# The last scaling of an encoder block, shared out over three engines

**Profile.** How to read it: one execution, slowest core, us unless ns; L and a number is a source line. 1 busy time by engine, 2 the same in 40 slices (tenths; PEclk the granted TensorE clock), 3 DMA queues, 4 the chain that set the end, 5 groups by cost and what they waited for, 6 DMA issues and landing times.

```text
span 1625.0 us, 22106 instructions
## 1 busy us (share of the span) xinstructions
PE 1612.2 (99%) x7184; PEld 1330.5 (82%) x7184; DVE 1155.4 (71%) x1532; ACT 887.3 (55%) x1116; POOL 179.3 (11%) x373
## 2 busy tenths in 40 slices
PE   9999999999999999999999999999999999999997
PEld 7888888888888888888888888888888888888886
DVE  5687787876566576665665757676766777899886
ACT  6755555554444444444445655666566565555553
POOL 2633255252000000000000000000000000000000
PEclk9999999999999999999999999999999999999998
DMA  8967566677666766676666577777777777656563
GB/s 280 298 219 245 178 194 200 209 229 217 202 195 193 243 214 196 205 232 209 225 218 210 153 223 203 221 218 217 216 217 219 220 207 223 212 200 236 192 208 139
DMA packets 203692, 346.76 MB, mean 213 GB/s; under 512 B 28952, under 2 KB 45161, under 8 KB 203113
## 3 DMA queue, kind: packets, MB, share of 16 engines
q1 hardware_dynamic: 190281, 335.65, 65.5%
q0 software_dynamic: 10240, 9.46, 2.0%
q10 hardware_dynamic: 3104, 0.80, 0.2%
HBM read 318.02 MB, written 2.10 MB: 197 GB/s over the span
## 4 chain that ended last, share of the span: by engine, by line
PE 97%; DVE 1%; DMA 1%; POOL 0%; issue 0%; ACT 0%; SPq 0%; DVEq 0%; ACTq 0%; POOLq 0%
PE PS L2016 16%; PE PS L2018 16%; PE PS L2017 16%; PE PS L2079 6%; PE PS L2081 6%; PE PS L2080 6%; PE PS L2352 3%; PE PS L2351 3%; PE PS L2350 3%; PE PS L2235 3%; PE PS L2237 3%; PE PS L2236 3%; PE PS L2337 1%; PE PS L2336 1%; PE PS L2335 1%; PE PS L2091 1%
## 5 line engine op out<-in xcount | busy, mean ns | idle before, releaser
L1280 DVE TENSOR_TENSOR w_lo<-raw,w_hi 128x1024 fp32r<-128x1024 f32 x336 | 408.8, 1223 | 295.9 <-ACT w_hi L782 294.8
L782 ACT ACTIVATE w_hi<-raw 128x1024 fp32r<-128x1024 f32 x336 | 353.8, 1058 | 312.5 <-PE PS L2018 258.3
L2016 PE MATMUL PS<-w_hi,hT_hi 128*128 128x512 f32 x1056 | 411.8, 390 | 0.0
L2018 PE MATMUL PS<-w_hi,hT_lo 128*128 128x512 f32 x1056 | 410.9, 389 | 0.0
L2017 PE MATMUL PS<-w_lo,hT_hi 128*128 128x512 f32 x1056 | 410.8, 389 | 0.0
L2016 PEld LDWEIGHTS PS<-w_hi,hT_hi 128*128 128x128 f32 x1056 | 198.2, 188 | 43.5 <-issue 2.7
L2018 PEld LDWEIGHTS PS<-w_hi,hT_lo 128*128 128x128 f32 x1056 | 198.2, 188 | 41.4
L2017 PEld LDWEIGHTS PS<-w_lo,hT_hi 128*128 128x128 f32 x1056 | 198.2, 188 | 40.9
L1391 DVE TENSOR_TENSOR w_lo<-raw,w_hi 128x1024 fp32r<-128x1024 f32 x129 | 156.0, 1219 | 75.7 <-ACT w_hi L864 75.4
L864 ACT ACTIVATE w_hi<-raw 128x1024 fp32r<-128x1024 f32 x129 | 135.8, 1059 | 102.6 <-PE PS L2081 68.6
L2079 PE MATMUL PS<-w_hi,hT_hi 128*128 128x512 f32 x336 | 132.1, 393 | 0.2 <-DVE w_lo L1391 0.2
(11 more groups left out here) (283 smaller groups left out, 2419.3 us busy)
## 6 DMA issues: line engine op xcount, KB each, us to landing
raw<-in_w_up_dram SPq DMA_DIRECT2D x176, 512.0 KB, 4.0
raw<-in_w_in_dram SPq DMA_DIRECT2D x98, 512.0 KB, 4.1
raw<-in_w_gate_dram SPq DMA_DIRECT2D x96, 512.0 KB, 4.6
raw<-in_w_down_dram SPq DMA_DIRECT2D x88, 512.0 KB, 4.4
raw<-in_w_mem_kv_dram SPq DMA_DIRECT2D x32, 512.0 KB, 5.6
raw<-in_w_o_dram SPq DMA_DIRECT2D x32, 512.0 KB, 4.1
up_moved<-up_stage SPq DMA_DIRECT2D x352, 32.0 KB, 2.8
raw<-in_w_conv_out_dram SPq DMA_DIRECT2D x16, 512.0 KB, 3.8
```

The costliest lines, as they stand in the source:

```text
L782: nc.scalar.activation(w_hi[i % RING][:], raw[i % RING][:], ACT.Copy).then_inc(hi_ready, inc)
L1280: nc.vector.tensor_tensor(w_lo[i % RING][:], raw[i % RING][:], w_hi[i % RING][:].bitcast(F32), ALU.subtract).then_inc(lo_ready, inc)
L2016: nc.tensor.matmul(o, a_hi, b_hi, start=first, stop=False)
L2018: last = nc.tensor.matmul(o, a_lo, b_hi, start=False, stop=last_k)
```

**Starting point.**

| what | us |
|---|---|
| median of three runs | 1626.21 (1626.05 to 1626.75) |
| the profiled execution | 1626.76 |
| its span | 1625.0 |
| TensorE busy | 1612.2 (99% of the span) |
| VectorE busy | 1155.4 (71%) |
| ScalarE busy | 887.3 (55%) |
| GpSimd busy | 179.3 (11%) |

**Reference program.**

```python
D_MODEL, SEQ, D_FF, EPS = 2048, 256, 5632, 1e-6

def rmsnorm(x, g):
    xf = x.astype(jnp.float32)
    y = xf * lax.rsqrt(jnp.mean(xf * xf, axis=-1, keepdims=True) + EPS)
    return (y * g.astype(jnp.float32)).astype(x.dtype)

# one layer, float32, 256 tokens; the mixers come before this
x = x + rmsnorm(merged @ w_o, g_mix_post)
h = rmsnorm(x, g_ffn_pre)
u = causal_dwconv(h @ w_up, ffn_conv_w)
gate, val = jnp.split(u, 2, axis=-1)
x = x + rmsnorm((jax.nn.silu(gate) * val) @ w_down, g_ffn_post)
```

**Modification.** The first chunk of each tile leaves VectorE. ScalarE multiplies it by `r_out`, and GpSimd then adds `x_res` to it. VectorE does chunks 1, 2 and 3. The sync engine stores the chunks in the order 1, 2, 0, 3, and before chunk 0 it waits for GpSimd. The same happens in both tiles.

```diff
@@ semaphores
-        ... out_ready, out_stored = ...
+        ... out_ready, out_scaled, out_added, out_stored = ...
@@ sync engine
             for t in range(NT):
-                for g in range(NCH):
-                    sp.wait_ge(out_ready, NCH * t + g + 1)
+                for g in (1, 2, 0, 3):
+                    if g == 0:
+                        sp.wait_ge(out_added, t + 1)
+                    else:
+                        sp.wait_ge(out_ready, 3 * t + g)
                     sp.dma_start(out[0, t * P:(t + 1) * P, g * CW:(g + 1) * CW],
                                  y_down[:, t, g * CW:(g + 1) * CW]).then_inc(out_stored, 16)
@@ GpSimd
             for t in range(NT):
                 pool.wait_ge(down_sum, t + 1)
                 rms(r_out[:, t:t + 1], sq_down[:, t:t + 1], D, 1)
+                pool.wait_ge(out_scaled, t + 1)
+                nc.gpsimd.tensor_tensor(y_chunk(0, t), y_chunk(0, t), x_res[:, t, 0:CW], ALU.add).then_inc(out_added, 1)
@@ ScalarE
                 nc.scalar.activation(y_chunk(NCH - 1, t), C_bank(NCH - 1, t), ACT.Square,
                                      accum_out=sq_part2[:, t, NCH - 1:NCH]).then_inc(down_sq, 1)
+                act.wait_ge(down_y, 1)
+                act.wait_ge(rms_ready, 6 + t)
+                nc.scalar.activation(y_chunk(0, t), y_chunk(0, t), ACT.Copy, scale=r_out[:, t:t + 1]).then_inc(out_scaled, 1)
@@ VectorE
                 dve.wait_ge(rms_ready, 6 + t)
-                for g in range(NCH):
+                for g in range(1, NCH):
                     if g == NCH - 1:
                         dve.wait_ge(down_y, NCH + t)
```

More of the change, by code:

```diff
@@ L302, in build_block_kernel @@
         b_sums, q_copied, folds, added = (sem(n) for n in ("b_sums", "q_copied", "folds", "added"))
-        down_sq, down_y, down_sum, out_ready, out_stored = (sem(n) for n in ("down_sq", "down_y", "down_sum", "out_ready", "out_stored"))
+        down_sq, down_y, down_sum, out_ready, out_scaled, out_added, out_stored = (sem(n) for n in ("down_sq", "down_y", "down_sum", "out_ready", "out_scaled", "out_added", "out_stored"))
         block = ctx.enter_context(nc.Block())
```

**Forecast.** The prediction took the stores' transfers behind the last matmul as the bound, ending at 1618.3 + 2.75 = 1621.05 us, with VectorE's 0.66 us gain lost in DMA queues; net 0 to -0.1 us gave 1626.15 us, range 1625.5 to 1626.9.

**After the run.** About level: a run takes 0.14% more time than it did.

The changed kernel took 1628.93 us (median of 20 runs, 1628.47 to 1629.36), against 1626.57 us for the kernel before (20 runs, 1625.90 to 1627.31). The difference of the medians is +2.36 us. The ratio is 1.0014, with a 95% interval of 1.0008 to 1.0021: slower, by 0.14%, and above the forecast range of 1625.5 to 1626.9 us. The profiled execution took 1628.8 us, with a span of 1627.0 us, 2.0 us longer than before.

A forecast was written before the change was run, and what follows sets the result against it.

The forecast's parts named there:

- the chain: Behind the last matmul: ScalarE's square, the sum, GpSimd's `r_out` at about 1616.66 us, four VectorE operations of 2.74 us, four stores.
- their end stays: Tile 1's store transfers, as many as before and first chunk ready as before, still end at 1618.3 + 2.75 = 1621.05 us.
- The sum: Net change of the kernel's time from the stretch behind the last matmul through the stores: 0 to -0.1 us.
- VectorE's saving: Behind the last matmul, VectorE drops its fourth operation; last chunk ready at about 1618.8 instead of 1619.4, some 0.66 us earlier.
- 0.65 + 1.0 us and the handovers: Chunk 0 after `r_out`: ScalarE's scaling 0.65, GpSimd's add 1.0, handovers 0.1; ready at 1618.45, in time for third place.
- The strongest way to slower: GpSimd and VectorE read the same memory at once, add takes 2 us or more; end about 0.5 us later, 1626.7 us.

**Why the prediction was wrong.**

**The main cause.** Each engine's program closes with an instruction that the profile calls DRAIN, and then the engines meet. The program ends only when GpSimd's DRAIN is over, about 8 us after GpSimd's last operation, and the change gave GpSimd a new last operation. Of tile 1, GpSimd used to be done with the reciprocal root. Now it waits 0.96 us for ScalarE and then adds for 1.61 us, so its last operation ends 2.57 us later after the root than before. The DRAIN ends 8.09 us after the last operation in the kernel before and 7.93 after it in the changed one. 2.57 - 0.16 = 2.41 us, against 2.36 us measured (1626.57 to 1628.93 us). Within the two profiled executions the root of the changed kernel came 0.37 us earlier, so the span grew by 2.03 us only. About 0.3 us of this is the spread of single executions (the profiled one lay 0.19 us above its median before, and 0.13 us below it after), and 0.07 us is a shorter handover from VectorE's sum to GpSimd (0.25 us in place of 0.32).

All seven kernels follow one rule; the end is 0.21 to 0.24 us after the later of two things, GpSimd's DRAIN and the sync engine's, which waits for the stores (us from the start, from the trace's records of each kernel's end; the middle columns are of one profiled execution, the last is of all runs):

| kernel | GpSimd's last operation ends | its DRAIN ends | sync engine's DRAIN ends | span | median |
|---|---|---|---|---|---|
| before | 1616.66 | 1624.74 | 1621.78 | 1624.98 | 1626.57 |
| changed | 1618.85 | 1626.78 | 1621.81 | 1627.01 | 1628.93 |
| no root for tile 1 (tile 1 scaled by tile 0's) | 1611.85 | 1619.94 | 1621.68 | 1621.89 | 1623.15 |
| three unread powers more | 1618.35 | 1626.44 | 1621.62 | 1626.67 | 1628.41 |
| change in tile 0 alone | 1616.18 | 1624.27 | 1621.30 | 1624.50 | 1626.34 |
| VectorE adds chunk 0 | 1616.36 | 1624.45 | 1621.49 | 1624.68 | 1626.69 |
| VectorE waits for GpSimd | 1618.43 | 1626.36 | 1623.63 | 1626.59 | 1628.41 |

Only the kernel without a root for tile 1 is bound by the stores.

**The step that failed.** The prediction followed the chain to the end of the transfers at 1621.05 us and took "their end stays" to mean that the program's end stays. It left 3.9 us between there and the end of the span at 1625.0 us without an owner, as a fixed tail. The first 0.7 us of them passed until the sync engine was done with the stores, at 1621.78 us. The next 3.0 us belonged to GpSimd, whose DRAIN ended at 1624.74 us, and the change touched GpSimd. The last 0.2 us are the meeting of the engines. Three powers on GpSimd, 1.8 us of work for nobody, made the kernel before 1.78 us slower. Leaving out GpSimd's root of tile 1 made it 3.5 us faster, 3.0 us of it by this tail and 0.5 us because VectorE no longer waited for that root. With the add alone moved from GpSimd to VectorE, and ScalarE's scaling and the new order kept, the kernel took 1626.69 us, as before.

**The sum was on the wrong path.** The time that the stores need after GpSimd's root doesn't bind: they were done 3.0 us ahead of GpSimd's DRAIN before (1621.78 against 1624.74) and 5.0 us ahead after. The forecast of "0 to -0.1 us" was for this path alone. With VectorE held back until GpSimd was done, so that the stores landed 1.8 us later than in the changed kernel, the program was still no slower than the changed one (1628.41 us against 1628.93).

Even for its own path the sum was too low. Counted from the end of the root, the sync engine's DRAIN came at 5.13 us before and at 5.53 us in the changed kernel, 0.4 us later, since chunk 0 was late for its place, the third, in the order of the stores; with the add on VectorE it came at 5.13 us again. In absolute times the two traces hide this, because the changed kernel's root came earlier. It cost nothing, as GpSimd's DRAIN ended later still.

The forecast also started from a median of three runs, 1626.21 us, where 20 runs gave 1626.57. This is 0.36 of the 2.78 us by which 1626.15 us was missed, and by itself it would not have taken the time out of the range.

**VectorE's saving.** It was said that VectorE's last chunk would be ready 0.66 us earlier. It was not: 1619.40 against 1619.43 us, and counted from the root 0.35 us later. Two rows of the changed kernel's timeline from 1617 us on show why:

```profile
1616.99 2.41 DVE L2006 SCALAR_TENSOR_TENSOR y_down<-y_down,r_out,x_res 128x512 f32<-128x512 f32 x2
```

```profile
1617.24 1.61 POOL L768 TENSOR_TENSOR y_down<-y_down,x_res 128x512 f32<-128x512 f32 x1 [0.96 <-ACT y_down L1278]
```

VectorE's last two operations took 2.41 us instead of 0.67 + 0.75; the last alone took 1.75 us and ended 0.55 us after GpSimd's add. While they overlapped each of the two was slower than alone, and chunk 0 was ready 2.57 us after the root (1616.28 to 1618.85), where 0.65 + 1.0 us and the handovers had been put at 1.8: with VectorE kept off, the add took 1.26 us instead of 1.61, and with the add taken off GpSimd, VectorE's last operation took 0.75 us. Tile 0 of the changed kernel shows the same, 1.64 us for the add and 1.78 us for VectorE's last operation. The Trainium skill, page "SBUF — State Buffer", section "Who interferes with whom", says that a VectorE instruction with two inputs in SBUF contends with a GpSimd instruction that reads SBUF; its section "SBUF: two separate sides" says that the one that starts first holds the shared ports for the whole instruction and the other is blocked. Both operations here are of that kind, and the trace agrees in direction and roughly in size: the add began at 1617.24 us while VectorE's second operation ran until 1617.73, and by the rule it would have waited 0.49 us; it was 0.35 us longer than alone. VectorE's last operation started during the add and by the rule would have ended 0.75 us after it; it ended 0.55 us after it. That the ports are the reason is the page's account; the runs show that each is slower beside the other, and by how much.

**What was right.** The time stayed within 0.2% of before (0.14%), as was given a chance of 0.97, but what moved it was on a path that the forecast didn't have. It was said that chunks made faster on VectorE would only wait in the DMA queues, which were nearly full at 365 to 391 GB/s. The runs bear this out: with VectorE held back until GpSimd was done, the four stores of tile 1 were issued within 1.5 us in place of 2.0, and their transfers took 2.89 us, as in the kernel before (first packet's start to last packet's end). The strongest way to slower that was named, GpSimd and VectorE in each other's way, did happen, and it had a part in the 0.4 us by which the stores came later, where 0.5 had been named; but its price was taken from the stores alone (1626.7 us), and they didn't set the end. Of the 2.57 us from the root to the end of GpSimd's add, 0.35 us is this contention; the rest is the wait for ScalarE (0.96 us) and the add itself (1.26 us).

**What stays open.** The runs show that the closing DRAIN of GpSimd lasts 7903 ns whenever it starts with GpSimd idle, in this kernel. What GpSimd does in that time wasn't tried, nor what would shorten it, nor whether it is as long in other programs.

**What to carry to other kernels.**

Account for the time between the last transfer and the end of the span before calling it fixed: look at the closing instruction of each engine, not at the releaser that the wait names, and find the engine whose closing instruction ends last. Here GpSimd's last operation costs nothing only if it ends some 8 us before the stores have landed. Where the same tail shows, work at the end of a program is moved off GpSimd, then, not onto it: in the kernel before 3.0 us lie between the stores and GpSimd's end. How much of it a kernel with tile 1's root on another engine would gain wasn't tried; the run that gained 3.5 us leaves the root out. Before an elementwise operation is given to GpSimd beside VectorE, count both as slower while they overlap.

**What the runs showed of the hardware that wasn't expected.**

GpSimd's closing DRAIN took 7903 ns in five kernels, whether it began at 1612.0 or at 1618.5 us, while the sync engine's took 7 ns. In the two kernels where it was issued together with GpSimd's add, it ended 7.93 us after the add. At the start of the program a DRAIN took 171 ns on GpSimd. The kernel before, instructions of the opening:

```profile
L2424 SPq DRAIN  x1: 7/7/7, 0.2 to 0.2; - x1
L2424 POOLq DRAIN  x1: 171/171/171, 0.3 to 0.3; - x1
```

A 128x512 float32 add took GpSimd 1.26 us alone (once) and 1.61 to 1.64 us beside VectorE (four times). VectorE's scale-and-add of the same size took 0.75 us alone, and 1.75 to 1.78 us when it started during GpSimd's add.
